# Down projection of the second expert stage as three rounded products, with its parts made on three engines

## The diff under test

In the second expert stage only, the down product is made like the up product: `hT_hi`, `hT_lo` are the rounded and the remaining part of the turned hidden rows (ScalarE, VectorE), and `dn_hi` and the low part, which takes the weights' place in the ring, are those of the down weights (ScalarE in two halves, GpSimd in two halves). On TensorE two float32 matmuls for each half of the output become six products of parts. `dn_hi` has two buffers, in space where the position table lay, so that this table is loaded after the down product of the last expert but one; parts of it move to other addresses.

```diff
--- before.py
+++ after.py
@@ -194,8 +194,9 @@
     ov = [[sem(f"over{layer}_{n}") for n in ("w", "x", "y", "pe", "act", "dve")] for layer in range(2)]
     ye, cb_t, cb_x = sem("y_early_landed"), sem("sum_turned"), sem("sum_x")
     tb_mm, tb_c = sem("table_product"), sem("table_copied")
-    at_p, at_sq, at_s, at_rt, at_e, at_n, at_r, at_wh, at_wl, at_hl = [sem("attn_" + n) for n in (
-        "product", "square", "square_sum", "root", "bank_read", "rows", "turned", "weight_hi", "weight_lo", "x_lo")]
+    at_p, at_sq, at_s, at_rt, at_e, at_n, at_r = [sem("attn_" + n) for n in (
+        "product", "square", "square_sum", "root", "bank_read", "rows", "turned")]
+    at_wh, at_wl, at_hl = [sem("cell_" + n) for n in ("weight_hi", "weight_lo", "x_lo")]
     sx_h, sx_l = sem("qk_hi"), sem("qk_lo")
     sm_s, sm_b, sm_m, sm_e, sm_r, sm_x, sm_y, sm_n, sm_t, sm_ta, sm_td, sm_pv = [sem("soft_" + n) for n in (
         "scores", "biased", "most", "exp", "rcp", "rcp_spread", "rcp_copied", "normed", "turned", "turned_act", "turned_dve",
@@ -264,6 +265,11 @@
             UNIT.extend((name, ("wup", e), None, q) for q in range(4))
         STREAM[name] = (first, 4, 4, 4, range(4), (0,) * 4, (), None)
         part_of[name] = range(first, len(UNIT))
+
+    def down_parts(b):
+
+        c, n = ring.of["wdn", 16 + b][:2]
+        return dn_hi[b % 2], CR[:, c * CELL:c * CELL + n]
 
     def up_done(layer, b):
         return w_done, part_of[f"exp{layer}"].start + 4 * b + 4
@@ -364,6 +370,8 @@
 
     htok, lt, hT = W(0, 6, 1024), W(6144, 2, 128), [W(6400 + i * 256, 2, 128) for i in range(2)]
     yb = [W(i * 1024, 1024) for i in range(2)]
+    hT_hi, hT_lo = [[WR[:, a + i * b:][:, 0:256].rearrange("p (a n) -> p a n", n=128) for i in range(2)] for a, b in ((6400, 256), (6144, 768))]
+    dn_hi = [HTR[:, :, :].rearrange("p c n -> p (c n)")[:, i * 3072:i * 3072 + 2048] for i in range(2)]
     xs = [W(9216 + i * 1024, 1024) for i in range(3)]
     xT = W(12288, 8, 128)
     xR = [(WR[:, 12288 + i * 1024:][:, 0:1024], (SQR[:, 2:4, :].rearrange("p a n -> p (a n)"), XR[:, :])[i]) for i in range(2)]
@@ -443,7 +451,7 @@
         n, t = QKV[j]
         return [x[:, :, t * 128:t * 128 + 128] for x in (KP if n == "kv" else QP[n])]
 
-    oh, tb, rel = HB[:, 0:2304], HB[:, 2304:4608], HB[:, 4608:4632]
+    oh, rel, tb = HB[:, 0:2304], HB[:, 2304:2328], HB[:, 2816:5120]
     TABLES = ((0, 0, 512), (0, 512, 512), (0, 1024, 512), (0, 1536, 256), (1, 1792, 256), (2, 2048, 256))
 
     def soft(o):
@@ -819,6 +827,8 @@
             def turn_hidden(b):
                 pe.wait_ge(mo_hd, at + b + 1)
                 pe.wait_ge(mo_hc, at + b)
+                if layer:
+                    pe.wait_ge(at_hl, 16 + b)
                 T.transpose(PS[:, 4, 0:128], hd[b % 2][:, 0:128], ident)
                 T.transpose(PS[:, 4, 128:256], hd[b % 2][:, 128:256], ident).then_inc(mo_ht, 1)
 
@@ -828,6 +838,18 @@
                 pe.wait_ge(mo_hc, at + b + 1)
                 pe.wait_ge(mo_ya, at + b)
                 pe.wait_ge(mo_yd, at + b)
+                if layer:
+                    pe.wait_ge(at_hl, 16 + b + 1)
+                    w = [x.rearrange("p (k n) -> p k n", n=1024) for x in down_parts(b)]
+                    for hf in range(2):
+                        s = slice(hf * 512, (hf + 1) * 512)
+                        for k in range(2):
+                            if hf == 0:
+                                pe.wait_ge(at_wl, 12 + 2 * b + k + 1)
+                            x = mm3(PS[:, 6 + hf, :], (hT_hi[b % 2][:, k, :], hT_lo[b % 2][:, k, :]), [v[:, k, s] for v in w],
+                                    k == 0, k == 1)
+                        x.then_inc(mo_dn, 1)
+                    return
                 for hf in range(2):
                     s = slice(hf * 512, (hf + 1) * 512)
                     mm(PS[:, 6 + hf, :], hT[b % 2][:, 0, :], w[:, 0, s], True, False)
@@ -1617,7 +1639,14 @@
             def hidden_turned(b):
                 act.wait_ge(mo_ht, at + b + 1)
                 act.wait_ge(mo_dn, 2 * (at + b - 1))
-                copy(hT[b % 2].rearrange("p a n -> p (a n)"), PS[:, 4, 0:256]).then_inc(mo_hc, 1)
+                copy((hT, hT_hi)[layer][b % 2].rearrange("p a n -> p (a n)"), PS[:, 4, 0:256]).then_inc(mo_hc, 1)
+
+            def down_hi(b, k):
+                if layer:
+                    act.wait_ge(*landed(("wdn", at + b)))
+                    act.wait_ge(mo_dn, 2 * (at + b - 1))
+                    copy(dn_hi[b % 2][:, k * 1024:k * 1024 + 1024],
+                         ring.ap(("wdn", at + b))[:, k * 1024:k * 1024 + 1024]).then_inc(at_wh, 1)
 
             def down(b):
                 act.wait_ge(mo_dn, 2 * (at + b) + 1)
@@ -1644,6 +1673,8 @@
                     split_hi(name, first + 4 * b + 8)
                 if b:
                     down(b - 1)
+                for k in range(2):
+                    down_hi(b, k)
                 hidden_turned(b)
             down(15)
 
@@ -2337,6 +2368,12 @@
                 dve.wait_ge(mo_ht, at + b - 1)
                 V.tensor_tensor(hd[b % 2], sg[b % 2], PS[:, 2 + b % 2, 256:512], ALU.mult).then_inc(mo_hd, 1)
 
+            def hidden_lo(b):
+                if layer:
+                    dve.wait_ge(mo_hc, at + b + 1)
+                    V.tensor_tensor(hT_lo[b % 2].rearrange("p a n -> p (a n)"), PS[:, 4, 0:256],
+                                    hT_hi[b % 2].rearrange("p a n -> p (a n)").bitcast(F32), ALU.subtract).then_inc(at_hl, 1)
+
             def turned(b):
                 for hf in range(2):
                     s = slice(hf * 512, hf * 512 + 512)
@@ -2380,6 +2417,7 @@
                     onehot(b + 4)
                 if b:
                     down(b - 1)
+                hidden_lo(b)
                 if b == 13:
                     overflow()
             down(15)
@@ -2924,9 +2962,18 @@
 
             for e in range(3):
                 gather(e)
+            def down_lo(b, k):
+                if layer:
+                    hi, lo = [x[:, k * 1024:k * 1024 + 1024] for x in down_parts(b)]
+                    pool.wait_ge(at_wh, 12 + 2 * b + k + 1)
+                    G.tensor_tensor(lo, ring.ap(("wdn", at + b))[:, k * 1024:k * 1024 + 1024], hi.bitcast(F32),
+                                    ALU.subtract).then_inc(at_wl, 1)
+
             for b in range(16):
                 if b + 3 < 16:
                     gather(b + 3)
+                for k in range(2):
+                    down_lo(b, k)
                 if b:
                     scatter(b - 1)
             pool.wait_ge(rt_blk, layer + 1)
@@ -3115,10 +3162,6 @@
             load("wup", e)
             if e > 19:
                 load("wdn", e - 1)
-            if e == 19:
-                sp.wait_ge(th_c, 24)
-                Y.dma_start(oh[0:33, :], A["onehot"]).then_inc(ld_work, 16)
-                Y.dma_start(rel[0:33, :], A["rel"]).then_inc(ld_work, 16)
         load("wdn", 31)
         early_rows(1)
         load("sbv", 0)
@@ -3126,6 +3169,9 @@
         for s, v in ring.of["ye", 1][5]:
             sp.wait_ge(s, v)
         second_rows(1, ring.of["ye", 1][3])
+        sp.wait_ge(mo_dn, 62)
+        Y.dma_start(oh[0:33, :], A["onehot"]).then_inc(ld_work, 16)
+        Y.dma_start(rel[0:33, :], A["rel"]).then_inc(ld_work, 16)
         overflow(1)
         rows(1, 4)
         keys = list(ring.of)
```

## The computation

```python
def hier_moe(h, w_rg, b_rg, w_re, b_re, w_gate, w_up, w_down):
    ...
    gates = jnp.sum(jax.nn.one_hot(expert_id, N_EXPERTS, dtype=jnp.float32) * e_w[..., None], axis=1)
    a = jnp.einsum('nd,edf->nef', hf, w_gate)
    b = jnp.einsum('nd,edf->nef', hf, w_up)
    hid = jax.nn.silu(a) * b * gates.astype(h.dtype)[..., None]
    return jnp.einsum('nef,efd->nd', hid, w_down).reshape(shp)
```

## Baseline

| what | value |
|---|---|
| device time, median of 3 | 2174.87 us (2169.89 to 2176.2) |
| span of the profiled execution | 2166.7 us |
| TensorE busy | 2088.2 us (96%) |
| VectorE busy | 1292.0 us (60%) |
| ScalarE busy | 1042.5 us (48%) |
| GpSimd busy | 127.5 us (6%) |
| 700 to 750 us, inside the second expert stage: TensorE, VectorE, ScalarE, GpSimd busy | 50.00, 39.64, 32.37, 11.02 us |
| the same stretch: granted TensorE clock, DMA share, GB/s | 1.00, 0.93, 357 |
| whole span: chain of waits through TensorE | 88% |

### Profiler output for the unedited kernel

One profiled execution on the slowest core, in us unless ns is written; L12 is line 12 of the kernel. 1 busy time (PEld: TensorE's weight loads), 2 busy tenths in 40 slices (PEclk: granted clock), 3 DMA queues, 4 the chain that ended last, 5 costly groups with the idle time before them and its releaser, 6 DMA issues.

```text
span 2166.7 us, 31438 instructions
## 1 busy us (share of the span) xinstructions
PE 2088.2 (96%) x13203; PEld 1660.2 (77%) x13203; DVE 1292.0 (60%) x1943; ACT 1042.5 (48%) x1580; POOL 127.5 (6%) x106
## 2 busy tenths in 40 slices
PE   7989989999998998999999999999999999999998
PEld 6657757777875675788788888889877778888887
DVE  4567768866637774355646766535245566766633
ACT  3556644455636664387844433324244455433322
POOL 0012212100011220000000000000000000000000
PEclk9999999999999999999999999999999999999999
DMA  9999970232337984311213323223222122323220
GB/s 404 362 355 382 379 311 1 78 118 84 113 131 278 358 342 180 127 39 40 78 39 117 117 78 117 88 98 111 78 100 85 66 89 78 117 78 117 78 107 39
DMA packets 39022, 322.77 MB, mean 149 GB/s; under 512 B 7471, under 2 KB 7599, under 8 KB 20015
## 3 DMA queue, kind: packets, MB, share of 16 engines
q1 hardware_dynamic: 26216, 287.54, 34.8%
q0 software_dynamic: 11200, 27.80, 3.7%
q10 hardware_dynamic: 1456, 5.32, 0.6%
HBM read 309.02 MB, written 24.19 MB: 154 GB/s over the span
## 4 chain that ended last, share of the span: by engine, by line
PE 88%; DVE 5%; ACT 3%; DMA 3%; issue 1%; SPq 0%; ACTq 0%; DVEq 0%; POOLq 0%
PE PS L167 81%; PE PS L1044 2%; DMA ring<-in_wmod 1%; PE PS L790 1%; PE PS L1396 1%; PE PS L1167 0%; ACT XH L1531 0%; DMA work<-ys 0%; DVE work L2721 0%; DMA ring<-ys 0%; DMA ring<-in_wexp 0%; DVE work L2791 0%; PE PS L929 0%; ACT work L1895 0%; ACT WR L1489 0%
## 5 line engine op out<-in xcount | busy, mean ns | idle before, releaser
L167 PE MATMUL PS<-HS,RS 128*128 128x512 f32 (+1 forms) x3224 | 727.9, 385 | 0.0
L167 PEld LDWEIGHTS PS<-HS,RS 128*128 128x128 f32 x3224 | 594.4, 188 | 121.0 <-issue 1.2
L2075 DVE TENSOR_TENSOR RS<-ring,RS 128x1024 fp32r<-128x1024 f32 x199 | 243.6, 1227 | 303.6 <-ACT RS L1489 303.6
L1489 ACT ACTIVATE RS<-ring 128x1024 fp32r<-128x1024 f32 x199 | 207.8, 1051 | 258.5 <-PE PS L167 258.5
L167 PE MATMUL PS<-RS,HS 128*128 128x512 f32 x1344 | 308.1, 390 | 3.1 <-DVE HS L2440 2.7
L167 PEld LDWEIGHTS PS<-RS,HS 128*128 128x128 f32 x1344 | 251.5, 188 | 56.2 <-issue 2.2
L2006 ACT ACTIVATE work<-work,vec 128x512 f32<-128x512 f32 x88 | 71.8, 816 | 240.0 <-DVE work L2859 240.0
L2075 DVE TENSOR_TENSOR CR<-ring,WR 128x1024 fp32r<-128x1024 f32 x128 | 153.3, 1222 | 32.6 <-ACT WR L1489 30.2
L1489 ACT ACTIVATE WR<-ring 128x1024 fp32r<-128x1024 f32 x140 | 146.7, 1057 | 45.7 <-PE PS L167 41.6
L1489 ACT ACTIVATE work<-PS 128x384 f32<-128x384 f32 (+2 forms) x198 | 89.1, 486 | 113.1 <-PE PS L823 37.7
L167 PE MATMUL PS<-work 128*64 128x128 f32 (+5 forms) x1728 | 129.8, 292 | 5.1 <-ACT work L1489 1.5
(11 more groups left out here) (317 smaller groups left out, 2864.7 us busy)
## 6 DMA issues: line engine op xcount, KB each, us to landing
ring<-in_wexp SPq DMA_DIRECT2D x32, 2048.0 KB, 10.8
ring<-in_wmod SPq DMA_DIRECT2D x24, 2048.0 KB, 10.5
ring<-in_ffnu SPq DMA_DIRECT2D x22, 2048.0 KB, 7.7
ring<-in_wexp SPq DMA_DIRECT2D x32, 1024.0 KB, 11.2
ring<-in_ffnd SPq DMA_DIRECT2D x10, 2048.0 KB, 7.3
ring<-in_dilqk SPq DMA_DIRECT2D x5, 2048.0 KB, 7.9
ring<-in_sbqk SPq DMA_DIRECT2D x4, 2048.0 KB, 7.8
ring<-in_dilv SPq DMA_DIRECT2D x3, 2048.0 KB, 7.7
```

The lines of the kernel that those rows point to most:

```text
L167: return T.matmul(out, l, r, start=start, stop=stop, skip_group_check=True)
L1489: return S.activation(out, x, ACT.Copy, **kw)
L2075: V.tensor_tensor(lo, src, hi.bitcast(F32), ALU.subtract).then_inc(w_lo, 1)
```

## On the chip

Run time went up by 0.55%.

The changed kernel takes 2185.08 us, the median of five runs (2179.93 to 2185.57), beside 2174.87 us for the kernel before. The medians differ by 10.2 us. The ratio of the two kernels' executions is 1.0055, with a 95% interval of 1.0039 to 1.0072, which makes the kernel about 12 us slower (0.0055 x 2174.87).

What follows compares the result with a forecast made beforehand. TensorE was taken to bound the second expert stage at 10.21 us an expert; 9.75 us saves 0.46 fifteen times, 7 us, less about 1.5 at the end: 5.5 us off 2174.87, so 2169.5 us, range 2161 to 2178.

Steps and rivals of the forecast that it cites:

- The product costs 0.76 us less an expert: Second expert stage, TensorE: twelve products of 2.76 us replace a 3.52 us down projection, at most 0.76 us less an expert.
- GpSimd's work costs only what it does to the scatter: Second expert stage, GpSimd: two subtractions of 2.77 us each precede the previous expert's scatter, which leaves some 4 us later.
- VectorE and GpSimd slow each other: Strongest way to slower, or a later scatter landing: loop passes 10.21 us by 0.3 to 0.4, 2181 us; chance slower 0.12.
- A loop through the scatter's buffer sets 9.75 us: Scatter landing, scaled copy, rounding, subtractions and hand-over: 20.1 us for two experts; 9.75 us an expert taken, saving 7 us.
- The end gives about 1.5 us back: End of second stage: last expert's parts start late, last scatter and table load come later, costing about 1.5 us.
- DMA bandwidth allows about 9.5 us: Second expert stage: the DMA engines, 93% busy at 10.21 us an expert, also allow about 9.5 us.

## Review

### Why the prediction was wrong

I had forecast 2169.5 us, 5.5 us less than before, within 2161 to 2178; the kernel took 2185.08 us, 10 to 12 us more than before. The main cause: each GpSimd subtraction blocks those VectorE operations that read two operands from SBUF, for as long as it runs. With two subtractions of 2.66 us for each expert, VectorE's one-hot operation went from 0.69 to 2.9 us whenever it fell beside one, and VectorE had 10.2 us of work an expert, more than TensorE's 9.5. That took away most of the gain of the shorter product: up to the first stop an expert took 10.2 us as in the kernel before, and the twelve intervals without a stop are together only 3.8 us shorter than before. The loss came because everything that follows VectorE came late, in the profiled execution as three long intervals between experts: two where TensorE stood for gathered rows, and the last.

With these subtractions left out and all else of the change kept, the kernel took 2164.8 us; with them on VectorE itself, 2171.49 us; with them on GpSimd, 2185.08 us, beside 2171 to 2175 us for the kernel before. The Trainium skill has this as a rule ("SBUF — State Buffer", section "Who interferes with whom"): a VectorE instruction with two SBUF inputs contends with a GpSimd instruction that reads SBUF, and the one that comes second waits for the whole of the first. The trace agrees: a one-hot operation begun 0.12 us after a 2.46 us subtraction ended 0.56 us behind it, and with one operand read from PSUM it took 0.68 us.

Point by point:

- *The product costs 0.76 us less an expert.* Mechanism right, size close. The product took 2.86 us instead of 3.52, 0.66 less; the pace that TensorE can hold is 9.5 instead of 10.2 us, shown where nothing else was in the way (subtractions left out and half of the down weights' load left out: 9.5 us an expert, TensorE busy 50.00 of 50 us). But with the parts made as in the change and the old product kept, the kernel took 2183.84 us, so this gain was worth nothing here.
- *GpSimd's work costs only what it does to the scatter.* This is the step that failed: the effect of GpSimd's work on VectorE was put at nothing in the sum, without a reason. I put two subtractions of 2.77 us on an idle engine (the size was right, 2.66) and asked only what waits behind them on that engine. In its place the runs showed a VectorE operation of 2.9 instead of 0.69 us and a VectorE that is full at 10.2 us an expert. I did name "VectorE and GpSimd slow each other" among the ways to slower, and gave slower 0.12; but I priced it through the scatter (2181 us), and not through VectorE's work and the gathers behind it, which made the loss.
- *A loop through the scatter's buffer sets 9.75 us.* It did not bind. The scatters landed in 10.7 us (median) where I had put 12.5; with that and the measured 5.3 us for two subtractions my own sum gives about 9.0 us an expert (an estimate), and no wait of an engine for a scatter's landing stands among the waits of the stage. With the one-hot operation's index row in PSUM and the subtractions still right before each scatter, an expert took as little as 9.5 us.
- *Gathers were not in the sum.* In the profiled execution they cost most of the loss. A gather's index step is VectorE's, so a VectorE that is 2.5 us behind sends the gather 2.5 us later, and it may then take 8.7 us to land before TensorE stops, where it had 12.0 us before. Two stops came from this, with intervals 5.1 and 7.6 us above the usual one. Lateness is only a part of them: these two gathers took 13.1 and 15.0 us to land, the others of the stage at most 11.6, those of the kernel before at most 11.7, and why is not shown. With half of the down weights' load left out, the gathers landed in 8.4 us, the stops were gone, and the kernel took 2176.56 us, 8.5 less; a part of that is a last interval of 12.3 instead of 15.3 us.
- *The end gives about 1.5 us back.* Under-sized for the last experts: VectorE's steps for the overflow blocks (a table that it makes once, late in the stage), and two pairs of its subtractions behind them, fell beside GpSimd's subtractions, and the interval between the last two experts was 15.3 us instead of 9.1. Behind the last expert's SiLU activation, TensorE's first turn of the work that combines the experts' results came 12.9 us later instead of 11.7, 1.2 us as forecast in size. The later load of the position table costs nothing: alone in the kernel before it gave 2172.27 us, 1.0006 of that kernel (0.9994 to 1.0018).
- *DMA bandwidth allows about 9.5 us.* Too kind. With the subtractions left out the pace went to 9.7 to 10.6 us after four experts, at 93 to 96% busy DMA engines; when the gathers were also sent earlier, they only landed later (16.2 instead of 11.3 us), and with a lighter load the pace was 9.5 us. So about 10 us is what the full load allowed in the profiled executions (the time with the lighter load, 2164.34 us, can't be told from 2164.8), and the change could have given little: without the subtractions the way from the first expert's SiLU to the last one's is 4.2 us shorter than before (145.2 instead of 149.4). The version that comes nearest with nothing left out, with the low parts on VectorE and one of its scaled copies on ScalarE, took 2167.8 us, 0.9981 of the kernel before (0.9967 to 0.9996).

What stays open: the timed medians differ by 10 us and the profiled spans by 17. How many gathers land late in an execution that is not profiled can't be seen, so the division of the loss between the stops, the last experts and the pace is known for the profiled executions only.

### What to carry to other kernels

Before work is given to an idle GpSimd, look for the VectorE operations that read two operands from SBUF in the same stretch, and count up to GpSimd's whole duration as VectorE's; here 5.3 us an expert on GpSimd (2185.08 us) was dearer than 2.4 us of the same work on a VectorE that was already 80% busy (2171.49 us). An engine that has slack still feeds gathers and the like: ask how much later each transfer may leave before its landing is waited for. And where a product gets cheaper in a stage whose DMA engines are 93% busy, look how far the pace can fall before they are full; here that was from 10.2 to about 10 us.

### What the runs showed of the hardware that I had not expected

- The wait also hits very small operations with one input in SBUF: a step on 128x7 numbers took 5.0 us instead of 0.17 while GpSimd made two subtractions, and a cast of 128x16 numbers took 2.33 us. By the records the step of 5.0 us began 0.26 us before the first subtraction and still ended with the second, so it is not always the later record that waits. The same section of the Trainium skill's page "SBUF — State Buffer" says that copies, casts and operations with a scalar can take the shared ports too, when their operands allow it; these two agree.
- The wait is for the whole instruction, so less work on GpSimd need not mean less wait: with one subtraction of 2.79 us an expert left on GpSimd and the other on VectorE, a pair of VectorE's subtractions took 4.54 us instead of 2.35, and the pace was 11.3 us, worse than with both on GpSimd (10.2) or both on VectorE (9.3 to 11.0). The order of VectorE's work was another too, so the pace is not the wait's alone. The wait goes both ways: that subtraction began while VectorE was in the first of the pair and took 2.79 us, where one undisturbed takes 2.34.
- After a long stop TensorE is slow for a while. After it stood from 827.3 to 831.7 us, its products began 0.43 us apart (833.43 and 833.85, next lines), and from 837 us on again 0.23 apart. The granted clock was 0.50 from 832.5 to 836.0 us and 1.00 from 837.0 to 841.0: the lower and the upper of its two levels, 1.2 and 2.4 GHz. Ten products went at the slow pace, so this stop cost about 2 us more than its own 4.4 (an estimate: 10 x 0.20). The stops for gathers cost more than their wait in the same way: behind the second, in which TensorE waited 5.5 us for rows, the products from 789.0 to 792.0 us were 0.43 us apart again, and from 750 to 800 us the clock was 0.93 where it was 1.00 in the kernel before.

```profile
833.43 0.63 PE L167 MATMUL PS<-WR 128*128 128x512 f32 x1
833.85 0.63 PE L167 MATMUL PS<-CR,WR 128*128 128x512 f32 x1
```
